# Moving the decay sums and decay levels of a gated linear attention, the low halves of the expert weights, and three early transfers

**Trace summary.** One profiled execution on the slowest core, in us unless ns is written; L12 is line 12 of the kernel. 1 busy time (PEld: TensorE's weight loads), 2 busy tenths in 40 slices (PEclk: granted clock), 3 DMA queues, 4 the chain that ended last, 5 costly groups with the idle time before them and its releaser, 6 DMA issues.

```text
span 1587.4 us, 20907 instructions
## 1 busy us (share of the span) xinstructions
PE 1507.0 (95%) x7237; PEld 1226.2 (77%) x7237; DVE 903.3 (57%) x1030; ACT 805.5 (51%) x932; POOL 883.5 (56%) x439
## 2 busy tenths in 40 slices
PE   4989888999999989999998999999999999999998
PEld 3767777677877768888776788887888777878886
DVE  4364667997777763334757733346333575763333
ACT  4443444776767654444547544435444445654443
POOL 3354622679999965555533555556555552165553
PEclk8889998999999999999999999999999999999999
DMA  9533343999899966555542676556556563265540
GB/s 315 183 108 119 95 136 120 309 348 355 307 348 345 336 229 205 187 185 186 192 153 80 212 241 193 187 189 198 185 186 191 170 221 107 75 201 190 185 159 27
DMA packets 186984, 315.71 MB, mean 199 GB/s; under 512 B 14736, under 2 KB 105504, under 8 KB 186784
## 3 DMA queue, kind: packets, MB, share of 16 engines
q1 hardware_dynamic: 180960, 301.74, 57.2%
q10 hardware_dynamic: 5952, 13.00, 2.4%
HBM read 313.65 MB, written 1.05 MB: 198 GB/s over the span
## 4 chain that ended last, share of the span: by engine, by line
PE 82%; DVE 8%; issue 3%; ACT 2%; POOL 2%; SPq 1%; DMA 1%; DVEq 0%; POOLq 0%; ACTq 0%
PE psum L591 18%; PE psum L593 18%; PE psum L592 18%; PE psum L825 5%; PE psum L827 5%; PE psum L826 5%; DVE sb_w_lo L1982 3%; PE psum L964 2%; PE psum L966 1%; PE psum L965 1%; PE psum L799 1%; PE psum L1197 1%; ACT sb_w_hi L1531 1%; PE psum L1119 1%; PE psum L637 1%
## 5 line engine op out<-in xcount | busy, mean ns | idle before, releaser
L2764 POOL TENSOR_TENSOR sb_w_lo<-sb_raw,sb_w_hi 128x768 fp32r<-128x768 f32 (+1 forms) x273 | 775.5, 2851 | 564.4 <-ACT sb_w_hi L1531 564.2
L1982 DVE TENSOR_TENSOR sb_w_lo<-sb_raw,sb_w_hi 128x1280 fp32r<-128x1280 f32 (+1 forms) x283 | 510.8, 1809 | 338.7 <-ACT sb_w_hi L1531 337.7
L1531 ACT ACTIVATE sb_w_hi<-sb_raw 128x2048 fp32r<-128x2048 f32 x283 | 541.7, 1915 | 272.5 <-PE psum L593 129.7
L591 PE MATMUL psum<-sb_w_hi,sb_x_hi 128*128 128x512 f32 x1344 | 537.2, 400 | 8.3 <-DVE sb_x_lo L2009 5.1
L593 PE MATMUL psum<-sb_w_hi,sb_x_lo 128*128 128x512 f32 x1344 | 525.4, 391 | 0.0
L592 PE MATMUL psum<-sb_w_lo,sb_x_hi 128*128 128x512 f32 x1344 | 525.3, 391 | 0.0
L591 PEld LDWEIGHTS psum<-sb_w_hi,sb_x_hi 128*128 128x128 f32 x1344 | 253.5, 189 | 67.3 <-DVE sb_x_lo L2009 7.2
L593 PEld LDWEIGHTS psum<-sb_w_hi,sb_x_lo 128*128 128x128 f32 x1344 | 253.2, 188 | 54.7
L592 PEld LDWEIGHTS psum<-sb_w_lo,sb_x_hi 128*128 128x128 f32 x1344 | 253.9, 189 | 48.8
L825 PE MATMUL psum<-sb_w_hi,sb_h_r 128*128 128x512 f32 x348 | 136.3, 392 | 0.4
L827 PE MATMUL psum<-sb_w_hi,sb_h_r 128*128 128x512 f32 x348 | 135.5, 389 | 0.0
(11 more groups left out here) (322 smaller groups left out, 1384.5 us busy)
## 6 DMA issues: line engine op xcount, KB each, us to landing
sb_raw<-ffn_wg SPq DMA_DIRECT2D x88, 512.0 KB, 4.0
sb_raw<-ffn_wu SPq DMA_DIRECT2D x88, 512.0 KB, 5.0
sb_raw<-ffn_wd SPq DMA_DIRECT2D x88, 512.0 KB, 4.3
sb_raw<-w_expert_gate SPq DMA_DIRECT2D x64, 512.0 KB, 4.0
sb_raw<-w_expert_up SPq DMA_DIRECT2D x64, 512.0 KB, 5.0
sb_raw<-w_expert_down SPq DMA_DIRECT2D x64, 512.0 KB, 4.5
sb_raw<-diff_w_in SPq DMA_DIRECT2D x24, 512.0 KB, 4.5
sb_raw<-na_w_in SPq DMA_DIRECT2D x24, 512.0 KB, 4.5
```

What stands on the lines that cost most here:

```text
L591: pe.matmul(bank, xh, wh, start=first, stop=False)
L1531: act.activation(w_hi[:, n % SPLIT, :], raw[:, n % RAW, :], ACT.Copy).then_inc(hi_done, 1)
L1982: dve.tensor_tensor(w_lo[:, n % SPLIT, 0:lo_cut(n)], raw[:, n % RAW, 0:lo_cut(n)], w_hi[:, n % SPLIT, 0:lo_cut(n)].bitcast(F32), ALU.subtr ...
L2764: pool.tensor_tensor(w_lo[:, n % SPLIT, lo_cut(n):CHUNK], raw[:, n % RAW, lo_cut(n):CHUNK], w_hi[:, n % SPLIT, lo_cut(n):CHUNK].bitcast(F3 ...
```

**Timings so far.**

| | before |
|---|---|
| median of 3 runs | 1587.81 us (1587.02 to 1588.29) |
| the profiled execution's own time | 1589.15 us |
| its span in the profile | 1587.4 us |
| TensorE busy, share of the span | 1507.0 us, 95% |
| VectorE, ScalarE, GpSimd busy | 57%, 51%, 56% |
| 20 to 30 us: TensorE busy, granted clock, DMA rate | 5.19 us, 0.87, 359 GB/s |
| 30 to 40 us | 1.30 us, 0.50, 391 GB/s |
| 40 to 50 us | 10.00 us, 0.77, 385 GB/s |
| 50 to 60 us | 8.93 us, 0.91, 118 GB/s |
| 80 to 90 us | 7.08 us, 0.94, 195 GB/s |
| 90 to 100 us | 6.09 us, 0.54, 18 GB/s |
| 260 to 500 us (experts) | 234.41 us, 0.99, 321 GB/s |

**Task.**

```python
def gla_chunked(q, k, v, log_a):                 # chunks of 64 tokens
    def step(state, inp):
        qi, ki, vi, gi = inp
        b = jnp.cumsum(gi, axis=2)               # the decay sums
        b_last = b[:, :, -1:, :]
        o_inter = jnp.einsum('bhtd,bhdv->bhtv', qi * jnp.exp(b), state)
        diff = b[:, :, :, None, :] - b[:, :, None, :, :]
        decay = jnp.exp(jnp.where(causal, diff, -jnp.inf))
        attn = jnp.einsum('bhtd,bhsd,bhtsd->bhts', qi, ki, decay)
        o_intra = jnp.einsum('bhts,bhsv->bhtv', attn, vi)
        new_state = jnp.exp(b_last[:, :, 0, :])[..., None] * state \
            + jnp.einsum('bhsd,bhsv->bhdv', ki * jnp.exp(b_last - b), vi)
        return new_state, o_inter + o_intra
...
def hybrid_mixer(h, w_in, b_forget, w_alpha_up, b_alpha, fox_out_gain, gla_out_gain, w_out):
    fq, fk, fv, ff, gq, gk, gv, gg, ga = jnp.split(h @ w_in, offsets, axis=-1)
    fox = rms_norm(forgetting_attention(fq, fk, fv, ff + b_forget), fox_out_gain)
    log_a = jax.nn.log_sigmoid(ga @ w_alpha_up + b_alpha) / 16.0
    gla = rms_norm(gla_chunked(gq, gk, gv, log_a), gla_out_gain) * jax.nn.silu(gg)
    return jnp.concatenate([fox, gla], axis=-1) @ w_out
...
def first_block(x, mem, ...):
    mem_n = rms_norm(mem, mem_norm)
    h = x + hybrid_mixer(rms_norm(x, mix_norm), ...)
    h = h + memory_cross_attention(rms_norm(h, cross_norm), mem_n, ...)
    h = h + hierarchical_moe(rms_norm(h, moe_norm), ...)   # 16 experts, gate, up and down
    return rms_norm(h, final_norm)
```

**Patch.** Where decay work, low parts and transfers stand.

- On the load queue the 1 MB of mem and the gains of the two attentions' outputs come behind the weights of gv, under semaphores of their own; mem had been sent by ScalarE's queue at the start. The gains of the next two norms are sent after gg has been taken out.
- VectorE splits the small columns before the second gqk chunk, and all of the first chunk's low part.
- The decay sums stand between the two halves of gv, and the levels stand one by one behind pieces of fq, fk and fv. The orders of ScalarE and VectorE follow.
- In the experts VectorE makes the whole low part of each chunk, GpSimd none.

```diff
-MIX_LOADS = 9
+MIX_LOADS = 7
 def lo_cut(n):
-    return LO_V + 128 if START["moe"] <= n < START["ffn1_0"] else LO_V
+    return CHUNK if START["moe"] <= n < START["ffn1_0"] else LO_V
...
 # SyncE (loads)
-            sp.dma_start(fox_gain, row(a["fox_out_gain"][0], 512)).then_inc(mixw_landed, 16)
-            sp.dma_start(gla_gain, row(a["gla_out_gain"][0], 512)).then_inc(mixw_landed, 16)
             load(3, columns(w_in, 4, OFF["gqk"]))
-            for name in PROJ[2:6]:
+            projection("gv")
+            sp.wait_ge(turned, 4)
+            sp.dma_start(mem[:, :, :], a["mem"][0].rearrange("(t p) c -> p t c", p=P)).then_inc(mem_landed, 16)
+            sp.dma_start(gla_gain, row(a["gla_out_gain"][0], 512)).then_inc(gla_gain_landed, 16)
+            sp.dma_start(fox_gain, row(a["fox_out_gain"][0], 512)).then_inc(fox_gain_landed, 16)
+            for name in PROJ[3:6]:
                 projection(name)
...
 # TensorE
-            projection("gv")
-            pe.wait_ge(logsig_done, 1)
...
-            projection("fq")
...
+            def decays():
+                pe.wait_ge(logsig_done, 1)
+                pe.wait_ge(q_out, 1)
...
+            projection("gv", decays)
...
-            level(0)
-            level(1)
-            projection("fk")
-            level(2)
-            level(3)
-            projection("fv")
+            projection("fq", None, None, None, {(0, 1): lambda: level(0)})
...
+            last.then_inc(u_done, 1)
+            projection("fk", None, None, None, {(0, 1): lambda: level(1), (1, 1): lambda: level(2)})
+            projection("fv", None, None, None, {(0, 1): lambda: level(3), (1, 1): lambda: level(4)})
             turn("mem", 0, mem)
-            level(4)
+            level(5)
             turn("mem", 1, mem)
-            level(5)
...
 # ScalarE
-            act.dma_start(mem[:, :, :], a["mem"][0].rearrange("(t p) c -> p t c", p=P)).then_inc(mem_landed, 16)
...
+            take_projection("gg")
             load_gains(NORM_AT["mix"] + 2)
-            take_projection("gg")
...
-            take_projection("gv")
-            act.wait_ge(mem_landed, 16)
-            for t in range(NT):
-                square("mem", t, mem[:, t, :], hidden_f[:, 0:1024])
+            split_through(PROJ_CHUNK["gv"] + 2)
             act.wait_ge(decay_done, 2)
             act.activation(gs, psum[:, 5, :], ACT.Exp).then_inc(suffix_out, 1)
...
-            split_through(PROJ_CHUNK["fq"] + 3)
             decay(0)
+            take_projection("gv")
             decay(1)
-            take_projection("fq")
+            act.wait_ge(mem_landed, 16)
+            for t in range(NT):
+                square("mem", t, mem[:, t, :], hidden_f[:, 0:1024])
+            split_through(PROJ_CHUNK["fq"] + 2)
             decay(2)
             decay(3)
...
 # VectorE
-            first_parts((2,))
+            first_parts((2, 3))
...
-            split_through(PROJ_CHUNK["gqk"] + 1)
-
+            split_through(PROJ_CHUNK["gqk"])
             dve.wait_ge(mixw_landed, 16 * MIX_LOADS)
+            split_small(w_small, w_small_parts)
             dve.tensor_copy(mixc_r, mixc[:, 0:2 * P])
-            split_small(w_small, w_small_parts)
             split_through(PROJ_CHUNK["gqk"] + 2)
...
-            take_projection("gv")
+            split_through(PROJ_CHUNK["gv"] + 2)
             dve.wait_ge(decay_done, 1)
             dve.tensor_copy(gb, psum[:, 4, :]).then_inc(gb_out, 1)
+            dve.wait_ge(gb_out, 1)
+            level_start(0)
...
             level_operand(0)
             level_start(1)
+            take_projection("gv")
             level_operand(1)
-            take_projection("fq")
+            level_start(2)
...
+            split_through(PROJ_CHUNK["fq"] + 2)
+            level_take(0)
+            level_operand(2)
+            level_start(3)
+            take_projection("fq")
             dve.wait_ge(u_done, 1)
...
 # GpSimd
-            pool.wait_ge(hi_done, 1)
-            pool.tensor_tensor(w_lo[:, 0, 1536:2048], raw[:, 0, 1536:2048], w_hi[:, 0, 1536:2048].bitcast(F32),
-                               ALU.subtract).then_inc(lo_p_done, 1)
+            pool.sem_inc(lo_p_done, 1)
...
-            split_through(START["cross_out"] + 3)
+            split_through(START["moe"] - 1)
             inverse_rms("moe")
-            swiglu("moe")
+            pool.sem_inc(lo_p_done, START["ffn1_0"] - START["moe"])
+            ahead[0] = START["ffn1_0"]
```

More of the change, by code:

```diff
@@ L337, in two_blocks @@
         first_landed, first_hi, first_lo = [sem(f"first_landed{k}") for k in range(4)], sem("first_hi"), sem("first_lo")
+        gla_gain_landed, fox_gain_landed = sem("gla_gain_landed"), sem("fox_gain_landed")
         ident_landed, first_gain = sem("ident_landed"), sem("first_gain")
@@ L1274, in first_projection @@
                             if (half, t) == (0, 0):
[L1275 to L1278, removed]
+                                pe.wait_ge(first_lo if k < 3 else lo_v_done, k + 1 if k < 3 else 1)
                             c = slice(512 * k, 512 * k + 512)
@@ L1309, in _ @@
             qk_turn("gla", gqk[:, :, 0:256], gqk[:, :, 256:512])
-            projection("gv")
-            pe.wait_ge(logsig_done, 1)
-            pe.wait_ge(q_out, 1)
-            for t in range(NT):
[L1314 to L1327, removed]
-            projection("fq")
-            pe.wait_ge(ks_ready, 1)
-            pe.wait_ge(ct_out, 1)
@@ L1332, in _ @@
[L1332 to L1340, removed]
+            def decays():
+                pe.wait_ge(logsig_done, 1)
+                pe.wait_ge(q_out, 1)
+                for t in range(NT):
+                    for f in range(2):
+                        last = pe.matmul(psum[:, 4, f * S + t * P:f * S + t * P + P],
+                                         lg[:, t, 8 + f * P:8 + f * P + P], cum, start=True, stop=True)
+                last.then_inc(decay_done, 1)
+                pe.wait_ge(k_out, 1)
+                for t in range(NT):
+                    last = pe.matmul(psum[:, 5, t * S:t * S + S], suf, lg[:, t, 8:264], start=True, stop=True)
+                last.then_inc(decay_done, 1)
+                for r in (0, 64):
+                    pe.matmul(psum[r:r + 8, 7, 0:P], lg[:, 0, 0:8], tri, start=True, stop=True)
+                    pe.matmul(psum[r:r + 8, 7, P:S], lg[:, 0, 0:8], ones, start=True, stop=False)
+                    last = pe.matmul(psum[r:r + 8, 7, P:S], lg[:, 1, 0:8], tri, start=False, stop=True)
+                last.then_inc(decay_done, 1)
@@ L1361, in level @@
                 last.then_inc(level_done, 1)
-            level(0)
-            level(1)
-            projection("fk")
-            level(2)
-            level(3)
-            projection("fv")
+            projection("fq", None, None, None, {(0, 1): lambda: level(0)})
+            pe.wait_ge(ks_ready, 1)
+            pe.wait_ge(ct_out, 1)
+            pe.wait_ge(proj_out0, 3)
+            pe.wait_ge(proj_out1, 3)
+            for c in range(3):
+                r = slice((c % 2) * 64, (c % 2) * 64 + 64)
+                for h in range(4):
+                    at = (c // 2) * 256 + (h // 2) * P
+                    last = pe.matmul(psum[(h % 2) * 64:(h % 2) * 64 + 64, 6 + c % 2, at:at + P],
+                                     gks[r, c // 2, h * 64:h * 64 + 64], gv[r, c // 2, h * P:h * P + P],
+                                     start=True, stop=True)
+            last.then_inc(u_done, 1)
+            projection("fk", None, None, None, {(0, 1): lambda: level(1), (1, 1): lambda: level(2)})
+            projection("fv", None, None, None, {(0, 1): lambda: level(3), (1, 1): lambda: level(4)})
             pe.wait_ge(proj_out0, 5)
@@ L1852, in _, with decay @@
             act.activation(lsg, lsg, ACT.Ln, bias=1.0).then_inc(logsig_ln, 1)
-            take_projection("gv")
-            act.wait_ge(mem_landed, 16)
-            for t in range(NT):
-                square("mem", t, mem[:, t, :], hidden_f[:, 0:1024])
+            def decay(l):
+                act.wait_ge(diff_ready, l + 1)
+                act.activation(ge, ge, ACT.Abs).then_inc(act_chain, 1)
+                act.wait_ge(act_chain, l + 2)
+                act.activation(ge, ge, ACT.Exp, scale=-1.0).then_inc(decay_exp, 1)
+            split_through(PROJ_CHUNK["gv"] + 2)
             act.wait_ge(decay_done, 2)
@@ L1861, in _ @@
             act.activation(gexp, gb, ACT.Exp).then_inc(expb_ready, 1)
-            def decay(l):
-                act.wait_ge(diff_ready, l + 1)
-                act.activation(ge, ge, ACT.Abs).then_inc(act_chain, 1)
-                act.wait_ge(act_chain, l + 2)
-                act.activation(ge, ge, ACT.Exp, scale=-1.0).then_inc(decay_exp, 1)
-            split_through(PROJ_CHUNK["fq"] + 3)
             decay(0)
+            take_projection("gv")
             decay(1)
-            take_projection("fq")
+            act.wait_ge(mem_landed, 16)
+            for t in range(NT):
```

(39 more changed lines are left out.)

**Predicted.** TensorE was taken to set the end almost everywhere. Savings of 13 us at the start, 2 us of clock there, 7 us at the levels and 2 us in the experts sum to 24 us: 1564 us, range 1554 to 1577.

**Outcome.** Change in run time: -1.7%.

| | before | after |
|---|---|---|
| median of 4 runs | 1587.41 us (1586.45 to 1588.29) | 1559.14 us (1558.24 to 1561.79) |
| the profiled execution's own time | 1589.15 us | 1558.25 us |
| its span in the profile | 1587.4 us | 1556.5 us |

The ratio is 0.9825 with a 95% interval of 0.9808 to 0.9842: 28.3 us faster by the medians, 30.9 us by the two profiled spans. The forecast was 1564 us, with a range of 1554 to 1577.

A forecast was written before the change was run, and what follows sets the result against it.

The forecast's parts named there:

- the three gains: Start: 13 us plus 2 us of clock; levels: net 7 us; experts: 2 us.
- its term for the experts, 2 us: Experts: VectorE alone readies each chunk sooner than with GpSimd, but TensorE hardly idles there, so 2 us.
- 13 us forecast: Mixer's start: closing most of the 13.5 us TensorE gap before the small logits takes off 13 us.
- 2 us of clock forecast: Mixer's start: granted clock of half, then 0.77, from 30 to 50 us recovers, giving about 2 us more.
- some 6 us forecast for its landing: Mixer's start: with about 2.5 MB out of the way, the second gqk chunk lands some 6 us earlier.
- 7 us forecast: Levels 0 and 1: 6.8 us of waits and about 2 us of clock, against a possible 2 us; net 7.
- The 2 us that the decay sums were to wait for the logarithms: Levels: decay sums come half a projection earlier and may wait 2 us for the logarithms, counted against the gain.
- The rival of the forecast: Experts: at VectorE's mean rate 2048 columns take 3.14 us, 20.3 us per expert, ending near 1599 us; slower 0.04.
- The forecast's 2.36 us, from the best row: Experts: at VectorE's best rate, 1.62 us for 1408 columns, 2048 columns take 2.36 us.

**Why the forecast held, and which of its terms were off.**

The change made the kernel 28.3 us faster, 1587.41 to 1559.14 us. It closed three losses on TensorE, which sets the end almost throughout: 16.6 us at the start, 9 us at the levels and 8.7 us in the experts. It gave 2.6 us back behind the experts. The forecast of 24 us had the direction right and ranked the three gains as they came. The step that failed is its term for the experts, 2 us, argued from TensorE hardly idling there; they gave 8.7. That the sum still came within 4.3 us is in part luck: the 2.6 us behind the experts, which it did not have, stand against that miss.

**The gap at the start: 13 us forecast, 13.9 measured, and 2 us of clock forecast, 2.7 measured.** TensorE had waited 13.5 us for VectorE to split the small columns. VectorE stood behind a 1 MB chunk, and that chunk stood behind mem and the gains on the link. Without them the chunk's high part began 8.1 us earlier (24.68 instead of 32.74 us), against some 6 us forecast for its landing. After the change the small logits start at 24.80 us instead of 38.70, and the next mark, behind gqk, is 16.6 us earlier; the 2.7 us beyond the gap are matmuls that had run at a granted clock of 0.50 to 0.77. The transfers and the order are both needed: with VectorE's old order put back TensorE waited 6.0 us again and the kernel took 1568.45 us; with the transfers put back to the front it waited 7.2 us, one step later, and the kernel took 1570.65 us.

**The levels: 7 us forecast, 9.0 measured.** The two waits of 2.9 and 3.9 us are gone, and with them the fall of the clock. With the start changed and the levels left as they were, the stretch took 87.1 us; with both, 78.1 us. The 2 us that the decay sums were to wait for the logarithms in their earlier place did not come. The 9.0 us are the upper end: in three runs with the new placement and an edit elsewhere the stretch took 79.7, 79.7 and 81.2 us, with a clock of 0.83 in one 10 us slice between 100 and 120 us, where it stayed at 1.00 after. TensorE is busy without a break over the six levels, 62 to 99 us in the kernel after (us, TensorE busy with its instructions, weight loads, VectorE, ScalarE, GpSimd, granted clock, DMA share, GB/s):

```profile
60.00:70.00 10.00, 10.00 (x75) 7.84 (x74) 6.15 (x9) 6.50 (x8) 3.72 (x2) 1.00 0.66 211
70.00:80.00 10.00, 10.00 (x55) 8.02 (x55) 7.89 (x12) 1.74 (x1) 9.63 (x8) 1.00 0.34 114
80.00:90.00 10.00, 10.00 (x67) 7.95 (x65) 6.80 (x8) 5.45 (x5) 5.81 (x3) 1.00 0.39 138
90.00:100.00 10.00, 10.00 (x76) 8.08 (x72) 9.69 (x12) 5.06 (x7) 5.16 (x3) 1.00 0.50 172
```

**The experts: 2 us forecast, 8.7 measured.** TensorE's busy time hid the loss: a matmul has 0.39 us in the records but the next starts 0.23 us behind it, so short waits between matmuls hardly show as idle time. Counting matmuls in stretches of equal length shows them. Two such stretches of the kernel before:

```profile
317.30:335.30 18.00, 17.44 (x77) 13.58 (x77) 18.00 (x9) 12.59 (x9) 11.47 (x7) 1.00 1.00 353
...
443.30:461.30 18.00, 18.00 (x80) 14.02 (x79) 14.33 (x9) 13.06 (x9) 18.00 (x7) 1.00 1.00 361
```

and one of the kernel after:

```profile
291.90:309.90 18.00, 18.00 (x83) 14.92 (x82) 16.12 (x9) 12.97 (x10) 0.00 (x0) 1.00 1.01 374
```

TensorE starts 77, then 80, then 83 matmuls in 18 us at full clock, and its weight loads are busy 13.58, 14.02 and 14.92 us. Most steps from one expert's hidden turn to the next took 18.0 us in the first kind of stretch, 17.4 in the second and 16.8 in the third. In the first VectorE is busy for all 18.00 us, in the second GpSimd is, in the third neither. The groups of those stretches, before, 299 to 336 us:

```profile
L1982 DVE TENSOR_TENSOR sb_w_lo<-sb_raw,sb_w_hi 128x1408 fp32r<-128x1408 f32 x13 | 36.1, 2822 | 0.0
...
L2764 POOL TENSOR_TENSOR sb_w_lo<-sb_raw,sb_w_hi 128x640 fp32r<-128x640 f32 x13 | 25.2, 1936 | 13.7 <-ACT sb_w_hi L1531 13.7
```

before, 443 to 461 us:

```profile
L2764 POOL TENSOR_TENSOR sb_w_lo<-sb_raw,sb_w_hi 128x640 fp32r<-128x640 f32 x7 | 20.5, 2955 | 0.0
L1982 DVE TENSOR_TENSOR sb_w_lo<-sb_raw,sb_w_hi 128x1408 fp32r<-128x1408 f32 x7 | 14.8, 2108 | 4.4 <-ACT sb_w_hi L1531 4.4
```

and after, 274 to 345 us:

```profile
L1983 DVE TENSOR_TENSOR sb_w_lo<-sb_raw,sb_w_hi 128x2048 fp32r<-128x2048 f32 x26 | 59.5, 2290 | 7.2 <-ACT sb_w_hi L1531 7.2
```

With GpSimd's help the slower of the two took 2.82 or 2.96 us for a chunk, with no slack left; without it VectorE takes 2.29 us for the whole, and TensorE sets the pace. The forecast had read the means over both kinds of stretch, 2.76 us for GpSimd and 2.16 for VectorE, and so took GpSimd for the slower of the two; in the first kind it is VectorE. The loss is not only GpSimd's own slowness: when GpSimd was given subtractions of its own that nobody waited for, VectorE's whole low part rose to 3.16 us, the experts' stretch from 267.6 to 322.6 us, and the kernel to 1620.24 us. With the experts changed alone, on the old start and the old levels, their stretch took the same 267.6 us and the kernel 1579.75 us. The rival of the forecast, that 2048 columns would take VectorE 3.14 us by its mean rate, thus came near the 3.16 us of a VectorE that works beside GpSimd, and fell because the change ended the sharing. The forecast's 2.36 us, from the best row, was near the 2.29.

The Trainium skill, page "VectorE: DVE Perf Modes", section "The TRN2 errata — SBUF-src ops pay a fixed extra latency per instruction", has 2291 ns for an fp32 tensor_tensor add of 2048; the trace agrees, with 2290 ns. The Trainium skill, page "SBUF — State Buffer", section "Who interferes with whom", says that a VectorE instruction with two SBUF inputs (SBUF is the core's on-chip memory) contends with a GpSimd instruction that reads SBUF. The run with the spare work agrees, with 3.16 us in place of 2.29.

**What the forecast did not have: 2.6 us lost behind the experts.** Both kernels pause there for the scatter and the next norm. Before, the clock stayed at 1.00; after, it fell (first two lines before, last two after):

```profile
570.00:580.00 10.00, 8.35 (x43) 6.75 (x44) 9.11 (x11) 6.27 (x9) 4.94 (x6) 1.00 0.27 105
580.00:590.00 10.00, 10.00 (x46) 8.29 (x45) 5.27 (x6) 6.75 (x8) 5.33 (x8) 1.00 0.70 226
...
530.00:540.00 10.00, 5.80 (x25) 3.88 (x24) 7.22 (x12) 6.08 (x9) 3.07 (x3) 0.91 0.37 117
540.00:550.00 10.00, 10.00 (x39) 8.06 (x39) 6.90 (x7) 4.75 (x8) 4.04 (x5) 0.75 0.56 189
```

TensorE's first matmul of the next feed-forward took 0.79 us against 0.50 before, at about the same wait (0.67 and 0.81 us). The loss is also there with the experts changed alone (26.4 us for the stretch) and not with the start changed alone (23.6 us); with the transfers at the front it is smaller (24.7 us). What exactly tips the clock there was not tried and stays open.

**The parts do not simply add up.** By the profiles the three gains come to 34.4 us, and the spans differ by 30.9. With the start changed alone the kernel was only 9.0 us faster, although TensorE reached the router 15.9 us earlier: in its profile 3.3 us went in the experts. VectorE was without idle time from 283 to 373 us there, where before it left that state near 340. The longer stay alone cost 0.55 us in one expert; at its end TensorE waited 2.15 us instead of 0.63 for VectorE to add a scatter, and the clock then fell to 0.64 for 4 us. The rest lies between the execution profiled before, 1589.15 us, and the 1585.82 us of that kernel beside these runs.

**What to carry to other kernels.**

Before splitting an elementwise job with two SBUF inputs between VectorE and GpSimd, time it on VectorE alone: here 2048 columns alone took 2.29 us, and 1408 of them with GpSimd's help 2.11 or 2.82 on average. Look for short stalls of a pipelined TensorE by its matmuls per stretch or its weight loads' busy time, not by its busy share. A wait on a late transfer can be two faults at once, as here: what is ahead of it on the link and what stands behind it in an engine's order; mend both.

**What the runs showed of the hardware that was not expected.**

VectorE and GpSimd, both reading two SBUF inputs in the experts, fell into one of two lasting states: VectorE without idle time at 2.82 us for its 1408 columns with GpSimd at 1.94 us for its 640, or GpSimd without idle time at 2.96 us with VectorE at 2.11 us. The first lasted until near 340 us in the one profiled execution of the kernel before, and beyond 370 us in that of the kernel with the start changed alone. Whether the start decides this, or it differs from one execution to the next, was not tried.

A VectorE copy of 128 x 256 with one SBUF input was longer beside GpSimd as well. It took 1.90 us where GpSimd was subtracting beside it, and ended 0.16 us behind that subtraction (37.99 against 37.83 us before); it took 0.28 us in the kernel after, with no such subtraction beside it.
